# Aligning SBUF addresses to 2048 bytes in a hybrid Fourier and pooling encoder block

**Profiler page.** One profiled execution on the slowest core, in us unless ns is written; L12 is line 12 of the kernel. 1 busy time (PEld: TensorE's weight loads), 2 busy tenths in 40 slices (PEclk: granted clock), 3 DMA queues, 4 the chain that ended last, 5 costly groups with the idle time before them and its releaser, 6 DMA issues.

```text
span 423.4 us, 6109 instructions; the slowest of 8 cores (418.6 to 423.4 us)
## 1 busy us (share of the span) xinstructions
PE 412.9 (98%) x2466; PEld 407.1 (96%) x2466; DVE 224.9 (53%) x343; ACT 179.9 (42%) x269; POOL 94.1 (22%) x98
## 2 busy tenths in 40 slices
PE   7899999999999999999999999999999999999993
PEld 7789999999999999999999999999999999999992
DVE  2788976976696566453545354535453333233203
ACT  4689773854443344434343434343433233322401
POOL 0370796000396011001000100010000011100201
PEclk9999999999999999999999999999999999999997
DMA  7999999472255145435343434343434444442003
GB/s 179 316 326 319 326 325 327 136 198 52 79 172 150 50 137 163 147 102 145 104 140 109 145 105 137 112 147 103 130 99 131 111 127 138 127 110 74 2 0 149
DMA packets 19755, 62.97 MB, mean 149 GB/s; under 512 B 2320, under 2 KB 4496, under 8 KB 19600
## 3 DMA queue, kind: packets, MB, share of 16 engines
q1 hardware_dynamic: 19584, 62.58, 49.0%
q10 hardware_dynamic: 144, 0.01, 0.1%
HBM read 61.01 MB, written 1.57 MB: 148 GB/s over the span
## 4 chain that ended last, share of the span: by engine, by line
PE 93%; DMA 2%; DVE 2%; SPq 1%; ACT 1%; issue 0%; POOL 0%; POOLq 0%; ACTq 0%
PE bank L876 27%; PE bank L877 27%; PE bank L878 27%; PE bank L924 10%; DMA xt_raw<-in_xt 2%; DVE w_lo L726 0%; SPq L360 0%; PE bank L956 0%; PE bank L1039 0%; DVE w_lo L677 0%; DVE xt_lo L682 0%; DVE n_lo L828 0%; SPq L363 0%; PE bank L1028 0%; ACT w_hi L515 0%
## 5 line engine op out<-in xcount | busy, mean ns | idle before, releaser
L677 DVE TENSOR_TENSOR w_lo<-w_raw,w_hi 128x1024 fp32r<-128x1024 f32 (+1 forms) x81 | 99.6, 1232 | 133.7 <-ACT w_hi L515 133.7
L515 ACT ACTIVATE w_hi<-w_raw 128x1024 fp32r<-128x1024 f32 (+1 forms) x81 | 84.0, 1038 | 88.9 <-PE bank L878 88.0
L876 PE MATMUL bank<-n_hi,w_hi 128*128 128x384 f32 x352 | 119.3, 339 | 0.3 <-DVE n_lo L828 0.3
L877 PE MATMUL bank<-n_lo,w_hi 128*128 128x384 f32 x352 | 118.9, 338 | 0.0
L878 PE MATMUL bank<-n_hi,w_lo 128*128 128x384 f32 x352 | 118.9, 338 | 0.0
L876 PEld LDWEIGHTS bank<-n_hi,w_hi 128*128 128x128 f32 x352 | 66.0, 187 | 0.7 <-DVE n_lo L828 0.6
L877 PEld LDWEIGHTS bank<-n_lo,w_hi 128*128 128x128 f32 x352 | 66.0, 187 | 0.1
L878 PEld LDWEIGHTS bank<-n_hi,w_lo 128*128 128x128 f32 x352 | 66.0, 187 | 0.0
L876 PE MATMUL bank<-h_hi,w_hi 128*128 128x384 f32 x176 | 59.5, 338 | 0.0
L877 PE MATMUL bank<-h_lo,w_hi 128*128 128x384 f32 x176 | 59.5, 338 | 0.0
L878 PE MATMUL bank<-h_hi,w_lo 128*128 128x384 f32 x176 | 59.5, 338 | 0.0
(11 more groups left out here) (138 smaller groups left out, 473.6 us busy)
## 6 DMA issues: line engine op xcount, KB each, us to landing
x_raw<-in_x SPq DMA_DIRECT2D x24, 512.0 KB, 14.3
w_raw<-in_w_gate SPq DMA_DIRECT2D x22, 512.0 KB, 3.6
w_raw<-in_w_up SPq DMA_DIRECT2D x22, 512.0 KB, 3.8
w_raw<-in_w_down SPq DMA_DIRECT2D x16, 512.0 KB, 3.8
w_raw<-in_w_out SPq DMA_DIRECT2D x8, 512.0 KB, 5.3
w_raw<-in_w_down SPq DMA_DIRECT2D x8, 384.0 KB, 3.3
w_raw<-in_w_in SPq DMA_DIRECT2D x5, 512.0 KB, 15.2
w_raw<-in_w_in SPq DMA_DIRECT2D x6, 256.0 KB, 7.8
```

The source lines that it names most:

```text
L515: act.activation(w_hi[i % SPLIT][:, 0:n], w_raw[i % RAW][:, 0:n], ACT.Copy).then_inc(w_hi_done, 1)
L677: dve.tensor_tensor(w_lo[i % SPLIT][:, 0:n], w_raw[i % RAW][:, 0:n], w_hi[i % SPLIT][:, 0:n].bitcast(F32), ALU.subtract).then_inc(w_ready, 1)
L876: pe.matmul(into, hi, m_hi, start=first, stop=False)
L877: pe.matmul(into, hi, m_lo, start=False, stop=False)
```

**Timings so far.**

| what | value |
|---|---|
| time, median of 3 runs | 427.7 us (426.02 to 427.86) |
| the profiled execution: own time, span | 425.24 us, 423.4 us (cores 418.6 to 423.4) |
| TensorE matmul busy | 412.9 us (98%), 2466 matmuls |
| VectorE, ScalarE, GpSimd busy | 224.9 us (53%), 179.9 us (42%), 94.1 us (22%) |
| chain that ended last | TensorE 93%, DMA 2%, VectorE 2% |
| lines 876, 877, 878 (the three matmuls of a product) in that chain | 27% each |
| granted clock of TensorE, mean | 0.995 to 0.998 of full speed |

**Task.**

```python
def encoder_layer(x, norm1_g, w_in, w_fourier, w_pool, pool_scale, w_out, norm2_g, w_gate, w_up, w_down):
    b, s, _ = x.shape
    h = rmsnorm(x, norm1_g)
    z = h @ w_in                                   # 1024 -> 1024
    za = z[..., :A_WIDTH].reshape(b, s, A_HEADS, A_HEAD_DIM)
    zb = z[..., A_WIDTH:].reshape(b, s, B_GROUPS, B_GROUP_DIM)
    ya = fourier_mix(za, w_fourier).reshape(b, s, A_WIDTH)       # real part of a 2-D FFT, then a matrix per head
    yb = pool_mix(zb, w_pool, pool_scale).reshape(b, s, B_WIDTH) # centred mean minus itself, then a matrix per group
    x = x + jnp.concatenate([ya, yb], axis=-1) @ w_out
    h = rmsnorm(x, norm2_g)
    x = x + (jax.nn.silu(h @ w_gate) * (h @ w_up)) @ w_down      # D_FF = 2816
    return x
# sequences of 2048 and 1024 tokens, float32, one layer, and a last rmsnorm over the result
```

**Patch.** The weight ring and everything behind it begins at a multiple of 2048 instead of 32; `front` is raised to the next multiple of 2048 as well, so that `xt`, `y`, `n` and `h` begin at such multiples. A row of the spectra takes 1664 bytes instead of 1560, with the same 390 values used. To make room, the scratch tiles `own_sq` and `own_sum` move from behind `x_raw` to the place of the later `window` tiles; `tab` and `xt_raw` move down by their 3840 bytes relative to `x_raw`. The instructions and their sizes stay.

```diff
+ROW = 2048
+SPEC_ROW = 416
...
-        start = -(-nc.sbuf_base // 32) * 32
+        start = -(-nc.sbuf_base // ROW) * ROW
...
         window_at = mixing_at + 4 * GROUPS * WIDE
+        own_sq, own_sum = (sb(f"own_{n}", [P, WIDE], at=window_at + 4 * WIDE * i) for i, n in enumerate(("sq", "sum")))
         d_at = window_at + 8 * WIDE
...
+        place[0] += -place[0] % ROW
         front = place[0]
         xt_hi = sb("xt_hi", [P, KT, WIDE], F32R)
         xt_lo = sb("xt_lo", [P, KT, WIDE], F32R)
         ring = place[0]
         x_raw = [sb(f"x_raw{i}", [P, D]) for i in range(X_RAW - X_OVER_XT)]
-        own_sq, own_sum = (sb(f"own_{n}", [P, WIDE]) for n in ("sq", "sum"))
         tab = sb("tab", [P, CHUNKS, TAB])
...
-        size = 4 * KT * 2 * SPEC
-        s_hi = sb("s_hi", [P, KT, 2, PASSES, ROWS], F32R, at=front)
-        s_lo = sb("s_lo", [P, KT, 2, PASSES, ROWS], F32R, at=front + size)
+        size = 4 * KT * SPEC_ROW
+        s_hi = sb("s_hi", [P, KT, SPEC_ROW], F32R, at=front)
+        s_lo = sb("s_lo", [P, KT, SPEC_ROW], F32R, at=front + size)
...
-                    act.activation(s_hi[:, f].rearrange("p a r t -> p (a r t)"), bank[f][:, 0:2 * SPEC], ACT.Copy,
+                    act.activation(s_hi[:, f, 0:2 * SPEC], bank[f][:, 0:2 * SPEC], ACT.Copy,
                                    scale=g1(f)).then_inc(s_hi_done, 1)
...
-                    tile(i, bank[h][:, 0:2 * SPEC], lambda k: s_hi[:, k, :, :, :].rearrange("p a r t -> p (a r t)"),
-                         lambda k: s_lo[:, k, :, :, :].rearrange("p a r t -> p (a r t)"), range(KT), True, True,
+                    tile(i, bank[h][:, 0:2 * SPEC], lambda k: s_hi[:, k, 0:2 * SPEC],
+                         lambda k: s_lo[:, k, 0:2 * SPEC], range(KT), True, True,
                          (lambda k: pe.wait_ge(s_ready, k + 1)) if h == 0 else None).then_inc(w_used, 1)
```

More of the change, by code:

```diff
@@ L715, in rest_of_spectrum @@
                     dve.wait_ge(s_hi_done, f + 1)
-                    dve.scalar_tensor_tensor(out=s_lo[:, f].rearrange("p a r t -> p (a r t)"), in0=bank[f][:, 0:2 * SPEC], scalar=g1(f),
-                                             in1=s_hi[:, f].rearrange("p a r t -> p (a r t)").bitcast(F32),
+                    dve.scalar_tensor_tensor(out=s_lo[:, f, 0:2 * SPEC], in0=bank[f][:, 0:2 * SPEC], scalar=g1(f),
+                                             in1=s_hi[:, f, 0:2 * SPEC].bitcast(F32),
                                              op0=ALU.mult, op1=ALU.subtract).then_inc(s_ready, 1)
```

**Estimate beforehand.** The prediction took TensorE, busy 412.9 of 423.4 us, as the bound, movable only by matmul pitch. Its terms summed to 0 us, with 0.7 us for saved line crossings, giving 427.0 us, range 420.5 to 430.0.

**Outcome.** New time over old: 0.9877, so faster.

| what | before | after |
|---|---|---|
| time, median of 6 runs each | 426.6 us (425.43 to 427.86) | 421.0 us (420.36 to 422.31) |
| ratio | | 0.9877, 95% interval 0.9858 to 0.9896 |
| profiled execution: slowest core | 423.4 us | 418.9 us |

A forecast was written before the change was run, and what follows sets the result against it.

The forecast's parts named there:

- its sum: Total over all stages: 0 us from the new addresses, with 0.7 us allowed in the faster direction.
- a case to which a chance of 0.30 was given: Whole kernel: the change makes it faster by over 0.5%, chance 0.30.
- TensorE bounds the span: Whole kernel: TensorE busy 412.9 of 423.4 us, 93% of the chain; outside the first slices only matmul pitch moves the end.
- The price: Gate, up and down projections: 1584 matmuls falling from 176.7 ns to the output projection's 173.4 would save 5.2 us; not expected.
- No change is likeliest: Whole kernel: within 0.5%, chance 0.57, because the same addresses are read at both pitches, y 335 ns and h 338 ns.
- the term for the pitch: Gate, up and down projections: the new addresses leave the matmul pitch as it was, 0 us.
- The slow pitch is the same for each k: Gate and up: some 1536-byte rows cross a multiple of 2048, some do not, yet 27 intervals are even to 10 ns.
- a saved line crossing: Moving rows: allowance of 0.7 us for the direction in which fewer line crossings would act.
- The spectra are worth 0.3 us at most: Spectra stage: 96 matmuls of 390 columns, so even 3 ns saved on each would be 0.3 us.
- The rival: Weight slots and moving rows on one 2048-byte phase collide: 3.3 ns more on 1584 matmuls, 433 us; slower had chance 0.13.

The follow-up runs named there:

- the first three experiments: Changed kernel with region back at 320 bytes, or ring back at 128; kernel before with float32 sum replaced: ratios 0.9943, 0.9973, 0.9891 against the kernel before.

**Why the prediction was right in its range and wrong in its mechanism.**

The prediction gave 427.0 us with a range of 420.5 to 430.0, and no change within 0.5% as the likeliest case. The kernel took 421.0 us, inside the range and near its low end. That it fell inside is luck and no success of the reasoning: its sum had 0.7 us for the whole change, and the range reached low enough only because it took in a case to which a chance of 0.30 was given. The main cause of the measured 1.2% is the first address of the weight ring. (In what follows y, n and h stand for the stages whose moving rows they are: output projection, gate and up, down; the region is the space that they share.) In the kernel before, with the ring 128 bytes past a multiple of 2048, TensorE runs the matmuls of n and h, all but the first 48 of 1584, at a pitch of 176.7 ns on five cores and 174.7 on three. With the ring at a multiple of 2048, or 256 bytes past one, it runs them at 173.3 ns on all eight, at a granted clock of 1.00. 1536 times 3.33 ns is 5.1 us, and the profiled slowest cores show 5.2 us less in these stages (3.4 in n, 1.8 in h). With the ring alone moved the kernel took 421.4 us against 426.5 us of the kernel before on the same chip (ratio 0.989, 0.9866 to 0.9914); the whole change took 421.0 against 426.6 us (0.9877).

Point by point:

- *TensorE bounds the span, and only the pitch of its matmuls can move it.* Right. VectorE and ScalarE are busy as before within 0.6 us, and the matmul count is unchanged.
- *The price: a fall from 176.7 to 173.3 ns would take 5.2 us away.* Right in size and place. From the 427.7 us that stood for the kernel before it gives 422.5 us, from the 426.6 us of its six runs 421.4; the measured median is 421.0 us. It was named as what could happen and then argued away.
- *No change is likeliest, since y had been read at the faster pitch from the very bytes from which h was read at the slower one, with the same weight slots.* This is the step that failed: the term for the pitch was put at nothing and measured 5.2 us. The observation is true of that trace. It shows that an address is not enough for the slow pitch; it does not show that the address isn't needed. The pitch has a history: in the kernel before, cores 1 and 3 run n at 173.3 ns at first, meet, 9 us into the stage, one float32 matmul with the all-ones matrix, and are at 176.7 ns behind it, at the same addresses, for the next 270 us. The same matmul leaves the kernel with the change at 173.3 ns on all eight cores. With that float32 matmul replaced by a bf16 one and all addresses of before, four of eight cores stayed at 173.3 ns to the end of h. Nor was y safe at these addresses: in that same kernel two cores ran y at 174.7 ns, and with the ring 128 bytes past a multiple of 2048 and the region at one, y ran at 175.5 to 176.0 ns on all eight. With the ring at a multiple of 2048 or 256 bytes past one, y ran at 173.3 ns at the full clock on every core of every trace.
- *The slow pitch is the same for each k, so line crossings aren't at work.* The reading is true and says little: in the traces here a stream of matmuls that has settled has one mean pitch, slow or fast, though some of its rows cross a line and some do not. Nor does a run show the 0.7 us that the sum had for a saved line crossing: once the ring is at a multiple of 2048, the pitch is 173.3 ns with the region at a multiple or 320 bytes past one. The prediction also looked at the moving rows first, and at the slowest core alone. The moving rows were not the cause: with the region of xt, y, n and h at a multiple of 2048 and the ring 128 bytes past one, the pitch was 176.0 ns on all eight cores, and with the ring moved and the region left 320 bytes past, it was 173.3 ns on all eight.
- *The spectra are worth 0.3 us at most.* Right: their stage took 20.0 us in both traces, and with nothing left of the change but the rows of 1664 bytes and the moved scratch the ratio was 1.0009 (0.9996 to 1.0021).
- *The rival, that rows beginning on one 2048-byte phase are fetched against each other, for 433 us.* It did not happen: with both on that phase no core is above 173.3 ns in n behind the sum, or in h.

The evidence against "no change" stood in the trace of before. Its cores ran the same instructions at the same granted clock of 1.00 (804 against 794 matmuls in the same 140 us), with spans of 418.6 to 423.4 us. A pitch that differs between cores of one run is not a fixed cost of the shape. Something was there to be won, and every core at the pace of the best stretch would have given a forecast of 422.5 us.

By the Trainium skill, page TensorE: Matmul & The Clock Gate, section "Back-to-back issue gap", the isolated gap of a matmul at the full clock is N / 2.4 + 2.5 ns, which is an estimate of 162.5 ns for 384 columns. No trace here reaches it: with a new stationary tile for each matmul, the best pitch is 173.3 ns. The Trainium skill says on the same page, section "Step-by-step: what each phase is for", that stationary and moving operands come in through read ports of their own. No run here tests that. By the measured 2 by 2 (ring and region, each moved and not) the place of the ring, which holds the stationary tiles, decides between fast and slow.

What stays open: what makes a ring at 128 bytes unstable, and whether 128 bytes past a multiple of 256 is the only bad start. All twelve slots moved together, so it is not shown whether `w_hi`, `w_lo` or even `w_raw`, which TensorE does not read, is the one that counts. In every kernel with the fast pitch on all cores all that lies behind the ring also stands 1920 bytes or more higher in SBUF than before; with the ring moved alone it kept its distance from a multiple of 2048, but no run kept its very addresses. No other start was tried than 0, 128 and 256 bytes past a multiple of 2048. What the float32 matmul does to the pitch rests on the traces of single executions, and the kernel with the bf16 matmul ran on another chip than the traced kernel before. By the Trainium skill, page SBUF — State Buffer, section "Specifications (TRN2)", a cacheline of SBUF is 16 bytes; all three starts are multiples of 16, so starting on such a line is not what tells them apart, and no run here tried a start off one.

**What to carry to other kernels.**

Where TensorE loads a new stationary tile for each matmul, try a ring of stationary tiles that starts at a multiple of 256 bytes; it costs at most 255 bytes of a partition and was worth 1.2% here, on chips that grant the full clock. Two such starts were measured, at 0 and at 256 bytes past a multiple of 2048. Also compare the cores of one run and the early and late parts of one stage for the same shape by their start-to-start pitch: where a core or a stretch does the same work at a better pitch and the same granted clock, ask what sets the rest apart; here all of them could have it. That the same address has been read at the good pace somewhere is no evidence that the address is harmless.

**What the runs showed of the hardware that was not expected.**

The pitch of a dense stream of matmuls can settle at one of several values: 173.3, 174.7, 176.0 and 176.7 ns for 384 columns at a granted clock of 1.00, with 175.5 ns in the output projection of one core. It was seen to hold for 270 us, and to change at a pause (173.3 to 174.7 ns on six cores of the kernel before, 3.5 us into gate and up, where two starts are 0.6 us apart) and at a single matmul of another type. All 16 cores of the two full-clock traces with the ring at 128 bytes were above 173.3 ns behind the float32 matmul; all 24 of the three with the ring at 0 or 256 bytes were at 173.3. The duration of a matmul in the trace doesn't give the pitch: in the kernel with the ring at 256 bytes its median is 336 ns at a pitch of 173.3 ns, and in the kernel with the change 334 ns at the same pitch.

On the chip of the first three experiments the granted clock fell to 0.81 in stretches, and there the matmuls of the same shape were 196.9 ns apart by their starts. A row of the kernel with the ring at 2048 and the region at 320 bytes, core 0, in the output projection:

```profile
134.00:137.00 3.00, 3.00 (x17) 3.00 (x17) 3.00 (x4) 1.54 (x2) 2.78 (x3) 0.81 0.58 178
```

The granted clock there is neither of the two levels of 1.2 and 2.4 GHz. TensorE had run matmuls without a pause before it and did so through it. At one column in each cycle, which is an estimate, 384 columns at 0.81 of 2.4 GHz would take about 197.5 ns, so at that clock the columns alone would account for the spacing, and at 1.00 (160 ns) they would not. The pitch there was 196.9 ns with the ring at 128 bytes too. The Trainium skill, page TensorE: Matmul & The Clock Gate, section "Seeing it yourself", tells of a peak-current limit at 13/16 (0.8125) of the full clock, a third value beside the two levels; the 0.81 of this row agrees with it. By the same section of the Trainium skill it comes once three cores of a die run dense matmuls; here the measurement differs: in the five traces of the kernels that took 421 to 427 us all eight cores ran them, at mean granted clocks of 0.991 to 0.999.
